# Five sums over the lanes: one f32 product with ones, or two fp32r products of a high and a low tile

## The diff under test

The tile of ones is declared fp32r (`unit`), with an f32 view of it under the old name. For "q", "kv" and "mlp" VectorE copies the total into a high tile and subtracts for a low tile (`split_total`), and signals `total_split`, for which TensorE now waits. For the deviations and for "second" the diagonal is made twice, as a high tile and as the rest (`diagonal_parts`). The five f32 products become two fp32r products each (`spread`). Besides, the positions' load signals the semaphore of the constants' load, and both are waited for at once.

```diff
-        ones = sb("ones", [P, P])
+        unit = sb("unit", [P, P], F32R)
+        ones = unit[:].bitcast(F32)
...
+        PARTS = {n: (oh[:, k, :], ol[:, k, :]) for n, k in (("deviations", 2), ("q", 3), ("kv", 2), ("mlp", 3), ("second", 0))}
...
+            def spread(bank, name):
+                high, low_ = PARTS[name]
+                pe.matmul(bank[:], unit[:], high, start=True, stop=False)
+                return pe.matmul(bank[:], unit[:], low_, start=False, stop=True)
+
             def sum_total(name):
 
                 pe.wait_ge(std_made, NORM_NO[name])
                 pe.wait_ge(sq_added, ADD0[name] + NTILES[name] - 1)
                 if name in SPREAD:
-                    pe.matmul(tr[1][:], ones[:], TOTAL.get(name, sq_total)[:, 0:S], start=True, stop=True)\
-                        .then_inc(sq_summed, 1)
+                    pe.wait_ge(total_split, 1 + list(SPREAD).index(name))
+                    spread(tr[1], name).then_inc(sq_summed, 1)
                     return
...
                 pe.wait_ge(diag_made, k + 1)
+                if name in PARTS:
+                    spread(tr[0], name).then_inc(bc_ready, 1)
+                    return
...
                     pe.wait_ge(deviations_placed, 1)
                     pe.wait_ge(xt_copied, H_COPIED[6])
-                    pe.matmul(tr[0][:], ones[:], te[:], start=True, stop=True).then_inc(deviations_spread, 1)
+                    spread(tr[0], "deviations").then_inc(deviations_spread, 1)
...
+            def diagonal_parts(name, r_, placed):
+
+                high, low_ = PARTS[name]
+                for q in range(QT):
+                    at = slice(q * P, (q + 1) * P)
+                    ins = dve.tensor_scalar(high[:, at], ident[:], r_[:, q:q + 1], None, ALU.mult)
+                step(ins)
+                for q in range(QT):
+                    at = slice(q * P, (q + 1) * P)
+                    ins = dve.scalar_tensor_tensor(low_[:, at], ident[:], r_[:, q:q + 1], high[:, at].bitcast(F32), ALU.mult,
+                                                   ALU.subtract)
+                ins.then_inc(placed, 1)
+
+            def split_total(name):
+
+                high, low_ = PARTS[name]
+                total = TOTAL.get(name, sq_total)[:, 0:S]
+                dve.wait_ge(sq_added, ADD0[name] + NTILES[name] - 1)
+                step(dve.tensor_copy(high, total))
+                dve.tensor_tensor(low_, total, high.bitcast(F32), ALU.subtract).then_inc(total_split, 1)
...
             c, j = phase("latent")
             for m in range(6):
                 lower(c + (m + 2))
...
-                    for q in range(QT):
-                        ins = dve.tensor_scalar(te[:, q * P:(q + 1) * P], ident[:], std[:, q:q + 1], None, ALU.mult)
-                    ins.then_inc(deviations_placed, 1)
+                    diagonal_parts("deviations", std, deviations_placed)
                 if m == 2:
                     dve.wait_ge(deviations_spread, 1)
                     dve.wait_ge(xt_copied, DT)
                     for f in range(DT):
                         dve.tensor_tensor(h[:, f, :], h[:, f, :], tr[0][:], ALU.mult).then_inc(h_restored, 1)
                 if m == 3:
+                    split_total("q")
                     norm_spread("q")
+                if m == 5:
+                    split_total("kv")
...
                 for m in range(4):
                     lower(c + (m + 2))
+                    if isinstance(trip, int) and half == 0 and m == 2:
+                        split_total("mlp")
                     evacuated(dve, j + m)
...
             dve.wait_ge(token_rstd, 1)
-            diagonal("second", rstd)
+            diagonal_parts("second", rstd, diag_made)
             lower(c + 4)
```

More of the change, by code:

```diff
@@ L307, in build @@
         AV_WORK = ((ta, tb), (te, bias))
-        mem_landed, vecs_landed, taps_landed, consts_landed, pos_landed = (
-            sem(n + "_landed") for n in ("mem", "vecs", "taps", "consts", "pos"))
+        mem_landed, vecs_landed, taps_landed, consts_landed = (
+            sem(n + "_landed") for n in ("mem", "vecs", "taps", "consts"))
+        total_split = sem("total_split")
         x_landed = [sem(f"x{q}_landed") for q in range(QT)]
@@ L501, in _ @@
                     sp.dma_start(qt[64:128, :].bitcast(I32), a["positions"][0].partition_broadcast(64))\
-                        .then_inc(pos_landed, 16)
+                        .then_inc(consts_landed, 16)
                 load(c + m, w_in, 2 * CONV + P * m, DT, P)
@@ L1768, in _ @@
                 dve.memset(small[:, 64 + k:65 + k], 0.0).then_inc(s_, 1)
-            dve.memset(ones[:], 1.0).then_inc(start_made, 1)
+            dve.memset(ones, 1.0).then_inc(start_made, 1)
             dve.memset(small[:, 0:1], EPS)
@@ L1810, in rope_arguments @@
                 r = slice(64, 128)
-                dve.wait_ge(consts_landed, 16)
-                dve.wait_ge(pos_landed, 16)
+                dve.wait_ge(consts_landed, 32)
                 ang, tmp = kt[r, :], logit[r, 0:S]
```

## The computation

```python
def rms_norm(x, g):
    xf = x.astype(jnp.float32)
    y = xf * lax.rsqrt(jnp.mean(xf * xf, axis=-1, keepdims=True) + EPS)
    return (y * g.astype(jnp.float32)).astype(x.dtype)
...
    u = rms_norm(h, norm_mix_g[l])                    # its deviations restore h from the normed rows
    q = rms_norm(c_q, q_norm_g) @ w_uq                # "q", 384 features
    kv = rms_norm(c_kv, kv_norm_g) @ w_ukv            # "kv", 256 features
    u = rms_norm(h, norm_mlp_g[l])                    # "mlp", 1024 features
    h = h + jnp.square(jax.nn.relu(u @ w_mlp1[l])) @ w_mlp2[l]
...
    h = rmsnorm(x, g_norm[layer])                     # "second", the second block's first norm
```

## The kernel as it stood

| | before |
|---|---|
| time, median of 3 runs (lowest to highest) | 1354.56 us (1354.35 to 1354.66) |
| the profiled execution, its time and its span | 1354.18 us, 1352.4 us |
| TensorE (PE) busy | 1336.3 us, 99% of the span |
| VectorE (DVE) busy | 934.5 us, 69% |
| ScalarE (ACT) busy | 585.6 us, 43% |
| GpSimd (POOL) busy | 71.4 us, 5% |
| chain that ended last | PE 94%, DVE 3%, ACT 2%, issue 1% |
| granted TensorE clock | 9 (of tenths of full speed, 9 is 90% or more) in all 40 slices |

### Its profile

How to read it: one execution, slowest core, us unless ns; L and a number is a source line. 1 busy time by engine, 2 the same in 40 slices (tenths; PEclk the granted TensorE clock), 3 DMA queues, 4 the chain that set the end, 5 groups by cost and what they waited for, 6 DMA issues and landing times.

```text
span 1352.4 us, 17616 instructions
## 1 busy us (share of the span) xinstructions
PE 1336.3 (99%) x6397; PEld 1092.6 (81%) x6397; DVE 934.5 (69%) x1494; ACT 585.6 (43%) x987; POOL 71.4 (5%) x60
## 2 busy tenths in 40 slices
PE   7999999999999999999999999999999999999998
PEld 6787777778888888888888888888888888888886
DVE  7768888785576543355445562598889988995685
ACT  7435655564455432114433344734343433333234
POOL 1000000102002000000013300000000000000000
PEclk9999999999999999999999999999999999999999
DMA  5333233243323333323333333322233223223332
GB/s 163 94 93 79 74 77 84 63 125 109 109 79 94 94 104 113 93 63 111 106 94 93 94 110 93 97 79 84 81 97 94 83 70 95 85 76 109 96 107 94
DMA packets 224104, 127.02 MB, mean 94 GB/s; under 512 B 21234, under 2 KB 214851, under 8 KB 224034
## 3 DMA queue, kind: packets, MB, share of 16 engines
q1 hardware_dynamic: 222418, 123.47, 31.8%
q10 hardware_dynamic: 1616, 2.62, 0.6%
HBM read 123.98 MB, written 2.10 MB: 93 GB/s over the span
## 4 chain that ended last, share of the span: by engine, by line
PE 94%; DVE 3%; ACT 2%; issue 1%; ACTq 0%; DVEq 0%
PE lin L663 26%; PE lin L666 25%; PE lin L667 25%; PE ob L1081 1%; PE sc L746 1%; PE sc L1037 1%; PE sc L1040 1%; PE sc L1041 1%; PE tr L759 1%; PE ob L783 1%; PE sc L770 1%; PE tr L1040 1%; PE lin L1040 1%; PE lin L1041 1%; PE tr L1041 1%
## 5 line engine op out<-in xcount | busy, mean ns | idle before, releaser
L1700 DVE TENSOR_TENSOR wl<-raw,wh 128x1024 fp32r<-128x1024 f32 (+2 forms) x235 | 287.6, 1231 | 64.4 <-ACT wh L1214 59.7
L1214 ACT ACTIVATE wh<-raw 128x1024 fp32r<-128x1024 f32 (+2 forms) x235 | 239.0, 1022 | 132.7 <-DMA raw<-in_w_mlp_dram 44.7
L663 PE MATMUL lin<-uh,wh 128*128 128x512 f32 x624 | 251.2, 402 | 1.3 <-DVE ul L1753 0.9
L667 PE MATMUL lin<-uh,wl 128*128 128x512 f32 x624 | 243.3, 390 | 0.0
L666 PE MATMUL lin<-ul,wh 128*128 128x512 f32 x624 | 243.1, 390 | 0.0
L663 PE MATMUL lin<-vh,wh 128*128 128x512 f32 x512 | 202.6, 396 | 0.2 <-DVE te L2320 0.2
L666 PE MATMUL lin<-vl,wh 128*128 128x512 f32 x512 | 199.6, 390 | 0.0
L667 PE MATMUL lin<-vh,wl 128*128 128x512 f32 x512 | 199.3, 389 | 0.0
L663 PEld LDWEIGHTS lin<-uh,wh 128*128 128x128 f32 x624 | 117.2, 188 | 29.7 <-issue 4.5
L666 PEld LDWEIGHTS lin<-ul,wh 128*128 128x128 f32 x624 | 117.3, 188 | 25.7 <-issue 2.9
L667 PEld LDWEIGHTS lin<-uh,wl 128*128 128x128 f32 x624 | 117.1, 188 | 24.7
(11 more groups left out here) (546 smaller groups left out, 2078.3 us busy)
## 6 DMA issues: line engine op xcount, KB each, us to landing
raw<-in_w_in_dram SPq DMA_DIRECT2D x100, 512.0 KB, 3.8
raw<-in_w_mlp_dram SPq DMA_DIRECT2D x64, 512.0 KB, 3.9
raw<-in_w_out_dram SPq DMA_DIRECT2D x16, 512.0 KB, 3.6
raw<-in_w_xkv_dram SPq DMA_DIRECT2D x8, 512.0 KB, 3.7
raw<-in_w_proj_b_dram SPq DMA_DIRECT2D x8, 512.0 KB, 3.7
raw<-in_w_proj_a_dram SPq DMA_DIRECT2D x8, 512.0 KB, 3.7
xtok<-in_x_dram ACTq DMA_DIRECT2D x4, 512.0 KB, 4.9
raw<-in_w_mla_out_dram SPq DMA_DIRECT2D x4, 512.0 KB, 3.5
```

The lines of the kernel that those rows point to most:

```text
L663: ins = pe.matmul(o, wh[:, slot, at], xh_, start=start, stop=False)
L667: return pe.matmul(o, wl[:, slot, at], xh_, start=False, stop=stop)
L1214: act.activation(wh[:, c.slot(4), 0:size], raw[:, c.slot(2), 0:size], ACT.Copy).then_inc(hi_made, 1)
L1700: dve.tensor_tensor(wl[:, c.slot(4), 0:size], raw[:, c.slot(2), 0:size], wh[:, c.slot(4), 0:size].bitcast(F32), ALU.subtract).then_inc(lo_ ...
```

## Timing with the edit

The edit hardly moved the run time (+0.49%).

The changed kernel takes 1361.01 us (median of 5 runs, 1360.78 to 1362.33), the kernel before 1354.66 us (median of 5, 1354.35 to 1355.54): the ratio is 1.0049, with a 95% interval of 1.0038 to 1.0060. That is slower, as forecast, but by 6.35 us where 4.1 us was forecast, and outside the range. The profiled execution took 1362.33 us, the longest of the five, with a span of 1360.6 us (before 1352.4 us).

A forecast was written before the change was run, and what follows sets the result against it. The prediction took TensorE to bound the kernel. Its terms, 4.4 us (q) + 0.55 us ("second") - 0.8 us (kv and mlp) = 4.15 us, gave 1358.7 us, slower, with a range of 1357.0 to 1360.2 us.

The forecast's parts named there:

- That the time rises, and where: At the q sum, TensorE comes before VectorE's split of the total and waits; slower overall, chance 0.89.
- the price of the wait: At the q sum, low tile ready about 42.2 us, pair ending near 42.7 us instead of 38.33 us.
- The term of 4.4 us: At the q sum: plus 4.4 us for the pair's later end, savings of the first two sums included.
- VectorE's later arrival: Before the q split, VectorE was taken to restore h from 35.05 to 39.9 us, as in the kernel before.
- The savings: At each of five sums, an fp32r pair saves 0.40 us against the f32 product, 2.0 us together.
- The sum of "second": At the second norm: diagonal about 1.0 us later from four more multiply-subtracts, less 0.40 us saved, plus 0.55 us.
- The way to the other side: VectorE reaches the q split before TensorE: minus 1.6 us, plus 0.55 us, giving 1353.5 us; chance of faster 0.03.

## Afterwards

### Why the prediction was right in its cause and wrong in its size

The main cause of the measured 6.35 us is one wait of TensorE, at the sum for the q norm, and the low clock that follows from it. With that one sum put back to an f32 product that waits for nothing, and the other four left as pairs, the kernel took 1354.58 us against 1354.87 us before; with the wait added to the kernel before, and no pair in it, 1362.01 us.

- **That the time rises, and where.** The forecast read in VectorE's program order that the split of the q total stands behind the restoring of h, so that TensorE comes first and waits. This held: TensorE came at 37.42 us and the low tile was ready at 42.93 us. Moving the split ahead of the restoring of h, with nothing else changed, gave 1355.37 us.
- **The step that failed: the price of the wait.** The forecast let the pair run right behind the wait and end at 42.7 us, plus 4.4 us for the q sum, and priced every product after that as before. It left out the clock. In the profiled execution the next weight product's piece of the chain began at 44.27 us instead of 38.33 us, plus 5.94 us. Of the 1.5 us too little, 0.7 us is that the low tile was ready at 42.93 us and not at 42.2 us, and most of the rest is that the pair itself ran at the low clock. Behind it came a cost that the forecast did not have at all: the next twelve weight products took 5.03 us (44.27 to 49.30 us in the chain) where the kernel before took 2.76 us (38.33 to 41.09 us), another 2.27 us. The term of 4.4 us measured 8.2 us there. The granted clock fell from 1.00 to 0.51 in 43.0 to 49.2 us, that is to 1.2 GHz, after TensorE had stood for 5.50 us. With the wait filled by products that nobody reads, the clock stayed at 1.00, and the stretch from the start of the sum to the thirteenth product behind it took 3.30 us instead of 6.05 us. The Trainium skill's page "TensorE: Matmul & The Clock Gate", in "What's actually happening", says that "the default state is throttled, and activity releases the throttle". The trace agrees: the clock was at 1.00 in the kernel before, where TensorE worked through, and fell while it stood (0.93 in 37.5 to 43.0 us, 0.51 behind it). The wait should have been priced at its own length and that of a slow stretch behind it.
- **The same by the medians.** With the wait filled, and so without the low clock, the kernel took 4.42 us more than the kernel before, close to the 4.1 us that was forecast; with the wait left empty it took 6.35 us more. So 1.9 us of the 2.2 us that the forecast lacked came with the empty wait and the low clock.
- **VectorE's later arrival.** The forecast let VectorE restore h when the kernel before does, at 35.05 us; it did so at 35.88 us. It left out the low diagonal for the deviations, which VectorE makes earlier in its order: with the q sum alone put back to f32, VectorE's first weight split starts as before (11.43 against 11.44 us) and the restoring 0.26 us later, at 35.31 us. The other 0.5 us belongs to this execution's start: its first transposes stood 0.21 us apart until 11.3 us, and in the kernel before only until about 10 us, with 0.11 us after that.
- **The savings.** 0.4 us for each pair against an f32 product held. The lag of the changed kernel, taken at the weight products around the sums, falls by 0.41 us over the kv sum (from 57.08 - 48.86 = 8.22 to 58.23 - 50.42 = 7.81 us) and by 0.40 us over the mlp sum (from 452.21 - 444.44 = 7.77 to 453.37 - 446.00 = 7.37 us). These two sums waited for nothing, as assumed.
- **The sum of "second".** The forecast had plus 0.55 us; it was 0.77 us. The four multiply-subtracts took 1.14 us instead of about 1.0 us, and TensorE waited 1.03 us.
- **The sum of the terms.** 5.94 + 2.27 - 0.41 - 0.40 + 0.77 = 8.2 us, and the spans differ by 8.2 us. This is the profiled execution, at 1362.33 us the longest of five, and 0.5 us of it is the later start; the median is 1.3 us lower. The profiled execution of the kernel before, at 1354.18 us, was 0.5 us below its median. Where the other executions are shorter is not recorded; all of them have a mean granted clock of 0.997 or 0.998, where the kernel before, run beside the experiments, has 0.999 or 1.000, so the low stretch is likely in each.
- **The way to the other side.** The forecast had 1353.5 us for the case in which VectorE splits the q total in time. Tried by moving the split, it gave 1355.37 us, within noise of the kernel before. A wait came up at the kv sum, which started 1.3 us after TensorE was there. So the pairs' 2.0 us of savings did not come through in that order either: VectorE's tiles for "second" and kv gave them back.

### What to carry to other kernels

When work for the bottleneck engine is made cheaper by a tile that another engine must first make, look up where that engine stands in its own program order at the moment the tile is wanted, for every place of use; here one of five cost more than all five could save. Where TensorE would have to stand about as long as here, price the products behind the wait at half clock as well: 5.5 us of waiting took 2.75 us more behind it in the traces, 1.9 us by the medians. Put the making of the tile ahead of long work whose result is wanted later, and then look at the next place, since an engine that is no longer held up comes earlier to it.

### What the runs showed of the hardware

TensorE's clock had fallen to 1.2 GHz after it had stood for 5.50 us, and for 5.07 us with no pair in the kernel. After waits of 1.03 us (before "second" in the changed kernel) and 1.14 us (before kv, with the q split moved ahead) the granted clock was still 1.00. Work did not bring the clock back at once: in the changed kernel TensorE was at work again from 43.08 us, and the spacing came back to 0.23 us only at 49.13 us. The low clock shows in the spacing, 0.427 us between products of 512 columns (44.07 to 48.76 us, eleven spacings) against 0.227 us at 1.00. The Trainium skill's page "TensorE: Matmul & The Clock Gate", in "Wait — 56ns, not 53.3ns?", has 426.7 ns for that width at 1.2 GHz, and the trace agrees.

The column of the granted clock does not tell every slow stretch. At the start of the changed kernel TensorE has nothing to do for 7.29 us; the transposes that come first stand 0.21 us apart and the later ones 0.11 us, while the column has 1.00 throughout. What slows them is not shown, so the spacing of the products is worth reading beside the column.
